# Two mixers inside one layer: which of them runs beside which projections

**Profiler page.** How to read it: one execution, slowest core, us unless ns; L and a number is a source line. 1 busy time by engine, 2 the same in 40 slices (tenths; PEclk the granted TensorE clock), 3 DMA queues, 4 the chain that set the end, 5 groups by cost and what they waited for, 6 DMA issues and landing times.

```text
span 1595.2 us, 24714 instructions
## 1 busy us (share of the span) xinstructions
PE 1541.8 (97%) x8723; PEld 1336.9 (84%) x8723; DVE 1251.6 (78%) x1455; ACT 1081.7 (68%) x1387; POOL 124.9 (8%) x111
## 2 busy tenths in 40 slices
PE   9999999999999999999999999999999999999993
PEld 8888899999988878887887887887887887887883
DVE  4588655554457757998998999999999998999995
ACT  5366554443447646887887887887787887787884
POOL 0015000000003501001001001001001001002001
PEclk9999999999999999999999999999999999999997
DMA  7531335355333179999999999999999999999961
GB/s 280 207 117 54 104 117 199 111 199 197 139 126 115 45 283 343 385 371 352 390 378 361 390 371 363 388 372 362 391 378 355 391 370 356 394 387 350 396 250 64
DMA packets 193213, 446.69 MB, mean 280 GB/s; under 512 B 7559, under 2 KB 9892, under 8 KB 193140
## 3 DMA queue, kind: packets, MB, share of 16 engines
q1 hardware_dynamic: 187616, 430.01, 73.5%
q0 software_dynamic: 5056, 15.31, 2.7%
q10 hardware_dynamic: 468, 0.40, 0.1%
HBM read 438.98 MB, written 8.81 MB: 281 GB/s over the span
## 4 chain that ended last, share of the span: by engine, by line
PE 87%; DVE 6%; ACT 3%; issue 2%; DMA 1%; POOL 0%; DVEq 0%; SPq 0%; POOLq 0%; ACTq 0%
PE bank L746 80%; PE bank L1078 2%; PE bank L843 1%; DVE w_lo L462 1%; PE bank L871 1%; DMA ring<-in_w_in_dram 1%; ACT w_hi L1424 1%; DVE w_lo L1800 1%; DVE tiles L1635 0%; PE bank L734 0%; DVE tiles L1519 0%; PE bank L818 0%; PE bank L718 0%; PE bank L703 0%; DVE expert_hT_lo L1892 0%
## 5 line engine op out<-in xcount | busy, mean ns | idle before, releaser
L1800 DVE TENSOR_TENSOR w_lo<-ring,w_hi 128x1024 fp32r<-128x1024 f32 x675 | 810.6, 1223 | 85.0 <-ACT w_hi L1424 54.9
L1424 ACT CAST w_hi<-ring 128x1024 fp32r<-128x1024 f32 x675 | 708.6, 1055 | 156.2 <-PE bank L746 155.5
L746 PE MATMUL bank<-w_hi,xg_hi 128*128 128x512 f32 x896 | 355.2, 396 | 3.5 <-DVE w_lo L1800 2.6
L746 PE MATMUL bank<-w_lo,xg_hi 128*128 128x512 f32 x896 | 349.5, 390 | 0.0
L746 PE MATMUL bank<-w_hi,xg_lo 128*128 128x512 f32 x896 | 349.0, 390 | 0.0
L462 DVE TENSOR_TENSOR w_lo<-ring,w_hi 128x1024 fp32r<-128x1024 f32 x138 | 175.3, 1273 | 141.1 <-ACT w_hi L455 141.0
L746 PE MATMUL bank<-x_hi,w_hi 128*128 128x272 f32 x864 | 253.9, 294 | 7.5 <-ACT vtok L1206 4.5
L746 PE MATMUL bank<-x_lo,w_hi 128*128 128x272 f32 x864 | 249.8, 289 | 0.0
L746 PE MATMUL bank<-x_hi,w_lo 128*128 128x272 f32 x864 | 249.4, 289 | 0.0
L746 PEld LDWEIGHTS bank<-w_hi,xg_hi 128*128 128x128 f32 x896 | 168.3, 188 | 42.8 <-DVE w_lo L1800 9.0
L746 PEld LDWEIGHTS bank<-w_lo,xg_hi 128*128 128x128 f32 x896 | 168.1, 188 | 35.9
(11 more groups left out here) (269 smaller groups left out, 1411.5 us busy)
## 6 DMA issues: line engine op xcount, KB each, us to landing
ring<-in_moe_w_dram SPq DMA_DIRECT2D x338, 1024.0 KB, 7.4
ring<-in_w_in_dram SPq DMA_DIRECT2D x14, 2048.0 KB, 8.5
ring<-in_dense_w_dram SPq DMA_DIRECT2D x14, 2048.0 KB, 7.9
ring<-in_w_out_dram SPq DMA_DIRECT2D x4, 2048.0 KB, 7.8
y_rows<-expert_y POOLq DMA_DIRECT2D x16, 256.0 KB, 3.8
ring<-in_dense_w_dram SPq DMA_DIRECT2D x2, 1536.0 KB, 7.0
ring<-in_dense_w_dram SPq DMA_DIRECT2D x2, 1024.0 KB, 5.4
y_rows<-tiles POOLq DMA_DIRECT2D x3, 512.0 KB, 9.6
```

The lines of the kernel that those rows point to most:

```text
L746: i = pe.matmul(out, *((w, x) if w_first else (x, w)), start=start and k == 0 and p == 0, stop=stop and k == len(pairs) - 1 and p == 2)
L1424: act.copy(WH[:, (len(UNITS) + m) % NW, :], src).then_inc(hi_ready, 1)
L1800: dve.tensor_tensor(WL[:, i, :], src, WH[:, i, :].bitcast(F32), ALU.subtract).then_inc(lo_ready, 1)
```

**Starting point.**

- time, median of 3: 1603.06 us (1599.8 to 1605.39)
- profiled execution: 1597.02 us, span 1595.2 us
- TensorE busy: 1541.8 us, 97% of the span
- VectorE busy: 1251.6 us, 78%
- ScalarE busy: 1081.7 us, 68%
- GpSimd busy: 124.9 us, 8%
- mean DMA rate: 280 GB/s
- layer 0: end of the last projection: 144.3 us
- layer 1: end of the last projection: 529.6 us
- layer 1: first output product: 561.16 us

**Task.**

```python
u = rmsnorm(h, norm_mix[l])
proj = u @ w_in[l]                                   # 1024 -> 3584
hq, hf, hv, hg, dq, dk, dv = split(proj, 512)
# recurrence (4 heads of 128)
log_f = logaddexp(log(lb), log1p(-lb) + log_sigmoid(hf)); k = -expm1(log_f)
S_new = exp(b_end) * S + (k * exp(b_end - b)).T @ hv
o     = (silu(hq) * exp(b)) @ S + decayed_causal_scores(silu(hq), k) @ hv
o_hg  = rmsnorm(o, hg_norm_w) * silu(hg)
# differential attention (4 heads, two maps each)
p     = softmax(dq @ dk.T / 8 + bias)
o_da  = rmsnorm((p[0] - lam * p[1]) @ dv, da_subln_w) * (1 - lam_init)
h = h + concat(o_hg, o_da) @ w_out[l]
h = h + (swiglu(rmsnorm(h)) if l == 0 else moe(rmsnorm(h)))
```

**Modification.** The seven blocks are projected in one list of 28 steps, `hf`, `hq`, `dq`, `dk`, `dv`, `hv`, `hg`. The recurrent gates and all eight levels run from step 4 to step 21, beside `hq`, `dq`, `dk` and `dv`. The attention units begin at step 18; what is left of them in layer 0 comes behind the last step. State and recurrent output are computed at steps 25 and 27. The mixed heads go to `w_out` with the recurrent ones first. The levels have their own rotation of PSUM banks, the level scores, states and key tokens have other places in SBUF, and the filler matmuls between the levels, the output and the norms are gone.

```diff
-ORDER1 = ["dq", "dk", "dv"]
-ORDER2 = ["hf", "hq", "hv", "hg"]
-MIX_ORDER = (4, 5, 6, 7, 0, 1, 2, 3)
+ORDER = ["hf", "hq", "dq", "dk", "dv", "hv", "hg"]
+STEPS = [(s, j) for s in ORDER for j in range(4)]
+MIX_ORDER = (0, 1, 2, 3, 4, 5, 6, 7)
...
-AT_VT = 12
-AT_KT = 13
+AT_REL = 3
 AT_LEVEL = 13
+AT_KT = 16
+AT_UNIT = 18
+AT_DV = 20
+AT_HV = 24
+AT_STATE = 25
+AT_O = 27
...
-LEVEL_BANKS = (3, 4, 5, 7)
...
+    banks = [3 + n % 5 if v <= 4 else 6 + n % 2 for n, (v, _) in enumerate(tasks)]
...
@@ TensorE
-                for i in range(16):
-                    project(l, ORDER2[i // 4], i % 4)
-                    if i < len(units):
-                        score(i)
-                    if 0 <= i - 2 < len(units):
-                        weights_t(i - 2)
-                    if 0 <= i - 3 < len(units):
-                        weigh_v(i - 3)
...
+                for i, (s, j) in enumerate(STEPS):
+                    project(l, s, j)
...
-                    if i >= AT_LEVEL:
+                    if 0 <= i - AT_LEVEL < len(LEVELS):
                         level_scores(i - AT_LEVEL)
...
+                    if 0 <= i - AT_UNIT < len(units):
+                        score(i - AT_UNIT)
...
+                    attention(i - AT_UNIT)
+                    if i == AT_STATE:
...
+                    if i == AT_O:
+                        pe.wait_ge(lv_drained, lv0 + len(levels))
+                        pe.wait_ge(qb_ready, l + 1)
...
+                for u in range(len(STEPS) - AT_UNIT, len(units) + 3):
+                    if u < len(units):
+                        score(u)
+                    attention(u)
+                    if u == len(STEPS) - AT_UNIT:
+                        mean_squares(l, MIX_ORDER[0:4])
...
-                for v in range(16 - AT_LEVEL, len(LEVELS)):
-                    if v == len(LEVELS) - 1:
-                        keep_clock(8)
-                    level_scores(v)
-                keep_clock(5)
...
-                keep_clock(5)
                 mean_squares(l, MIX_ORDER[4:8])
@@ ScalarE
+                for u in range(len(STEPS) - AT_UNIT, len(units) + 3):
+                    if u < len(units):
+                        exps(u)
+                    attention(u)
+                    if u == len(STEPS) - AT_UNIT:
+                        sigmoid_of_tmp(1, 0)
+                        inverse_roots(l, MIX_ORDER[0:4])
+                        sigmoid_of_tmp(1, 1)
+                        sigmoid_of_tmp(1, 2)
                 act.wait_ge(av_drained, av0 + len(units) // HEADS)
                 act.activation(MS_DA[:, :, o0:T], ODA[:, :, o0:T], ACT.Square).then_inc(mix_sq, 1)
...
+                inverse_roots(l, MIX_ORDER[4:8])
                 mix_halves(l, MIX_ORDER[0:4])
...
-                inverse_roots(l, MIX_ORDER[4:8])
                 mix_halves(l, MIX_ORDER[4:8])
```

More of the change, by code:

```diff
@@ L90, in level_tasks, with level_banks, level_drains @@
             if LEVELS[v] * 2 <= SEG[s][1]]
+def level_banks(layer):
+    tasks = level_tasks(layer)
+    banks = [3 + n % 5 if v <= 4 else 6 + n % 2 for n, (v, _) in enumerate(tasks)]
+    drains = [max([m + 1 for m in range(n) if banks[m] == banks[n]], default=0) for n in range(len(tasks))]
+    return banks, drains
+def level_drains(layer, bank):
+    return max(n + 1 for n, b in enumerate(level_banks(layer)[0]) if b == bank)
 def general_tasks():
@@ L98, in general_tasks @@
             order.append(("ssq", 2))
[L99 to L105, removed]
-        for i in range(16):
-            order.append(("proj", l, ORDER2[i // 4], i % 4))
-            if i == AT_VT:
-                order += [("vt", l, "hv", g) for g in range(3)]
+        for i, (s, j) in enumerate(STEPS):
+            order.append(("proj", l, s, j))
+            if l == 0 and i == AT_REL:
+                order += [("rel", h) for h in range(HEADS)] + [("xT", c) for c in range(DC)]
             if i == AT_KT:
                 order += [("kt", l, g) for g in (0, 1)]
-        order += [("state", l, g) for g in (0, 1)]
+            if i == AT_DV:
+                order += [("vt", l, "dv", g) for g in range(3)]
+            if i == AT_HV:
+                order += [("vt", l, "hv", g) for g in range(3)]
+            if i == AT_STATE:
+                order += [("state", l, g) for g in (0, 1)]
+            if i == AT_O:
+                order += [("o", l, g) for g in segs_out(l)]
         order += [("ms", l, c) for c in MIX_ORDER[0:4]]
@@ L136, in prefix_slots @@
     for l in (0, 1):
-        slots += [("w_in", (l, s)) for s in ORDER1 + ORDER2]
+        slots += [("w_in", (l, s)) for s in ORDER]
         slots += [("w_out", (l, half)) for half in (0, 1)]
@@ L163, in prefix_units @@
     for l in (0, 1):
-        for s in ORDER1 + ORDER2:
+        for s in ORDER:
             units += [(SLOT_OF[("w_in", (l, s))], "cols", j, HW, ("proj", l, s, j)) for j in range(JC)]
@@ L765, in ready @@
                         pe.wait_ge(u_ready, DC + c + 1)
-                product(("proj", l, s, j), range(DC), ready if (s, j) == (ORDER1[0], 0) else None)
+                product(("proj", l, s, j), range(DC), ready if (s, j) == STEPS[0] else None)
             def mean_squares(l, heads):
@@ L792, in _ @@
                     sum_squares(2)
[L793 to L806, removed]
                 units = attention_units(l)
@@ L813, in score @@
                     kn = q0 + qn
-                    if units0 + i > 0:
+                    if i == 0:
+                        pe.wait_ge(lv_drained, lv0 + max(level_drains(l, b) for b in (3, 4, 5)))
+                        if l == 0:
+                            pe.wait_ge(bias_in, 16)
+                    else:
                         pe.wait_ge(biased, units0 + i)
@@ L872, in level_scores, with attention @@
                         ins.then_inc(lv_full, 1)
[L874 to L877, removed]
-                    project(l, ORDER2[i // 4], i % 4)
-                    if i < len(units):
-                        score(i)
-                    if 0 <= i - 2 < len(units):
-                        weights_t(i - 2)
-                    if 0 <= i - 3 < len(units):
-                        weigh_v(i - 3)
-                    if i == AT_VT:
-                        drained(pe, ("proj", l, "hv", JC - 1))
-                        to_tokens(l, "hv", HV, 1)
+                def attention(u):
+                    if 0 <= u - 2 < len(units):
+                        weights_t(u - 2)
+                    if 0 <= u - 3 < len(units):
+                        weigh_v(u - 3)
+                for i, (s, j) in enumerate(STEPS):
+                    project(l, s, j)
+                    if l == 0 and i == AT_REL:
+                        pe.wait_ge(rel_rep, 1)
+                        for h in range(HEADS):
+                            task = ("rel", h)
+                            bank_free(task)
+                            fin(pe.matmul(gbank(task)[:, 0:RELW], RELB[:, h, :], ONEHOT, start=True, stop=True), task)
+                        for c in range(DC):
+                            turn_input("xT", c, lambda t: ident[:, :] if t < 2 else ident[0:META, 0:META])
                     if i == AT_KT:
@@ L911, in _ @@
-                mean_squares(l, MIX_ORDER[0:4])
+                    if 0 <= i - AT_UNIT < len(units):
+                        score(i - AT_UNIT)
+                    if i == AT_DV:
+                        drained(pe, ("proj", l, "dv", JC - 1))
+                        to_tokens(l, "dv", DV, 0)
+                    if i == AT_HV:
+                        drained(pe, ("proj", l, "hv", JC - 1))
+                        to_tokens(l, "hv", HV, 1)
+                    attention(i - AT_UNIT)
+                    if i == AT_STATE:
+                        for g in (0, 1):
+                            tn = SEG[g][1]
+                            task = ("state", l, g)
+                            drained(pe, ("kt", l, g))
+                            drained(pe, ("vt", l, "hv", g))
+                            bank_free(task)
+                            for h in range(HEADS):
+                                ins = pe.matmul(gbank(task)[:, h * P:(h + 1) * P], KTOK[0:tn, g, h * P:(h + 1) * P],
+                                                vtok[0:tn, 1, g, h * P:(h + 1) * P], start=True, stop=True)
+                            fin(ins, task)
@@ new lines, in _ @@
+                    if i == AT_O:
+                        pe.wait_ge(lv_drained, lv0 + len(levels))
+                        pe.wait_ge(qb_ready, l + 1)
+                        for g in segs_out(l):
+                            t0, tn = SEG[g]
+                            task = ("o", l, g)
+                            drained(pe, ("vt", l, "hv", g))
+                            if g > 0:
+                                drained(pe, ("state", l, g - 1))
+                            bank_free(task)
+                            for h in range(HEADS):
+                                o = gbank(task)[:, h * P:h * P + tn]
```

(122 more changed lines are left out.)

163 lines of the change are left out of this document (37 added, 126 removed).

**After the run.** Change in run time: +1.9%.

The changed kernel took 1632.15 us (median of 4, 1630.56 to 1636.1), the kernel before 1602.99 us on the same chip: ratio 1.0192, 95% interval 1.0176 to 1.0209. It is 29 us slower. The profiled execution took 1631.78 us against 1597.02.

What follows compares the result with a forecast made beforehand. TensorE was taken to bound both mixers: layer 0 gives back 5 us and layer 1 10, each pays 13, so 11 lost; 4 to 6 us of saved waits leave about plus 6. With clock risk: 1610 us, range 1597 to 1621.

Steps and rivals of the forecast that it cites:

- slower: Whole kernel: slower by over 0.3%, chance 0.56; within 0.3% had 0.27, faster by over 0.3% had 0.17.
- TensorE's time beside the projections is paid in full: Both mixers: TensorE hardly waits under the projections, so every matmul moved there costs its full time.
- the moved products at 13 us a layer: Projections: levels and states add 14 to 15 us, less some 2 for four small attention units; each layer pays 13.
- The new tails: Last projection to first output product: ScalarE sets about 26 us against 31 in layer 0, 21.5 against 31.5 in layer 1.
- spreading attention and gates would save TensorE 4 to 6 us of waits: Projections: attention and gates crowded on VectorE; spreading them saves 4 to 6 us of TensorE's waits over both layers.
- a lower clock would cost 1 to 4 us in a layer: Output products: TensorE almost idle 5 to 8 us twice; a 0.50 clock meeting them costs 1 to 4 us a layer.
- The row by which the forecast argued: Router stage: granted clock was 0.50, half of 2.4 GHz, which the forecast took to follow a quiet stretch of TensorE.
- the removed filler is what costs the clock: Tails: with 4.5 us of clock-keeping filler gone from layer 0's, TensorE is almost idle 5 to 8 us twice.

**Why the prediction was wrong.**

The kernel became 29 us slower, and 1610 us, a range of 1597 to 1621 and "slower" had been forecast: the direction was right, the size was far off.

**The main cause.** The change took work out of two tails (the time from a layer's last projection to its first output product) and put it where TensorE is the limit, and there the stages grew by more than the moved work. In the profiles the projections of the two layers grew by 21.3 and 22.4 us, 43.7 together, and the tails shrank by only 1.5 and 9.7 us. Of the 43.7 us, 10.7 are time in which TensorE newly stood without work, some 14 are, as an estimate, its lower clock, and 18.9 are left for the moved products. The products less what the tails gave back are then 8 us. The rest is waits and clock, which the forecast had with the wrong sign or next to nothing.

Runs bear this out in part. With filler matmuls alone put into the changed kernel's tails it took 1617.8 us instead of 1632.2: by the ratios 10 us and by the medians 14 us of the 29 went, and the mean clock, 0.971 to 0.976 without it, was 0.982 to 0.987. Some 17 us remain at a clock like that of before (0.985 to 0.993). With most of the level products (levels 3 to 7 of 8) issued a second time, that filled kernel took 20.5 to 23.6 us more, and TensorE's waits beside the projections stayed as long as they were (8.6 us in layer 0): the added products do not slip into the waits, so products and waits are both paid for.

**That TensorE's time beside the projections is paid in full: right.** The same doubled products made those stages 21.7 us longer, for 20.5 us of products. In the kernel before, the same doubling cost 11.0 us by the medians, and made the two tails 14.7 us longer. But about 5 us of that difference are a lower clock in layer 0, as an estimate (0.93 over 155.9 us against 0.96 over 141.7), so that it is no clean measure of what the old tails hid. The forecast put the moved products at 13 us a layer; the stages leave 18.9 for both.

**The new tails, forecast at 26 us against 31, and 21.5 against 31.5, set by ScalarE: right in kind and nearly in length, too hopeful in layer 0.** They were 28.0 and 21.75 us. Matmuls added to them, which also raised the clock there, left them almost as long (27.7 and 20.4 us). The last attention unit did wait behind the gate's sigmoid and the first roots; these ended 15 us after the last projection, as forecast, but the second roots at 27 and not at 23. Up to the first output product the old tails had taken 29.4 and 31.4 us, so layer 0 gave back 1.5 us and not 5. The 31 of the forecast ran on into the first output products, which came at 173.72 us and flowed without a break from 178.23. In that next stage TensorE's time without work fell by another 1.2 us (3.6 to 2.4).

**That spreading attention and gates would save TensorE 4 to 6 us of waits: this step failed, with the wrong sign.** TensorE's time without work beside the projections rose by 10.7 us (4.3 to 8.6 and 3.9 to 10.3). What the forecast looked at came true: in layer 0 the two waits of before, 2.4 us for ScalarE's copy of value tokens and 1.9 us for VectorE's softmax, are gone. It did not ask what would meet in the new order. The last levels now meet the first attention units: two level products in each layer wait 3.9 us for VectorE's masked copy out of a PSUM bank, and two turns to tokens wait 3.8 us for a ScalarE copy that is queued behind an attention unit's exponentials. In layer 0, ahead of the exponentials that hold up the first of these, ScalarE was idle for 5.57 us, waiting for VectorE, so that there the order in its queue and not its load holds the copy back. A dependence that VectorE met in a tail, where it held up a chain, now holds up the engine that bounds the stage. Against the forecast this term is 15 to 17 us off, more than the range was wide on that side.

**That a lower clock would cost 1 to 4 us in a layer, behind the tails: this step failed too, in place and in size.** Behind and in the tails a lower clock did come, and there the filler brought back 4.1 us in both layers together. But the forecast put nothing at all for the clock beside the projections, and there it was 0.94 and 0.96 on average where the kernel before had 1.00: an estimated 14 us of full clock in the profiled execution. The clock was 0.50 from 182 to 194 us, when TensorE had almost nothing to do, from 41 to 51 us, and near the 2 us waits of the last levels (116 to 120, 518 to 522 and 528 to 533 us). The page "TensorE: Matmul & The Clock Gate" of the Trainium skill, section "HAM oscillation — how this bites in real kernels", says that waits between groups of matmuls let the clock be throttled again, so that the next group starts at the low level; the trace agrees at 182 to 194 us, with 0.50 against 1.00 in the tail of the kernel before.

The stretch from 41 to 51 us is of another kind, as TensorE was busy throughout: there the change runs eight turned chunks of the input in a row behind four bias products. Spread two by two between projection steps the dip was gone; moved to the same place in the kernel before, they brought one (0.54 over 36 to 46 us). The time moved little in both, 3.4 us less and 2.4 us more, and neither is clear of noise. The row by which the forecast argued, 0.50 in the router stage of the kernel before, doesn't show a clock that falls after quiet either: TensorE was never idle there for over 1.3 us, and it was in a run of small products (8 columns each) when the clock fell near 594 us.

**That the removed filler is what costs the clock: only half a cause.** The kernel before without this filler took 1602.3 us against 1600.9 (ratio 1.0015, 0.9998 to 1.0032), and its layer 0 tail 29.42 us against 29.44, at a clock of 1.00. Here filler was free to remove where real matmuls filled the tail; the change removed both.

Two things are open. One is how the last 17 us divide between new waits and moved products. The stages give 10.7 us of waits and 8 us of products (43.7 less 10.7 of waits and 14.1 of clock is 18.9, less 11.2 us of tail), but no run took the new waits away alone, by another order on VectorE and ScalarE or by more than the two PSUM banks that the last levels now have. The other is why filler in the tails brought back more than the 4.1 us that lie there and behind. About 5 us of the 14 in the profiles are a stretch of half clock from 17 to 27 us that comes in some executions of either kernel or its variants; for the 4.0 us in layer 1's projections the runs show no reason.

**What to carry to other kernels.**

Moving work out of a tail pays only if the engine that it runs on has room where it goes. To price a move, double that work once in the old place and once in the new one and compare stage by stage, at the same clock. When two chains swap places, look for what now meets at their seam, above all for a small copy that the bounding engine waits for and that is queued behind work which itself waits. When a tail is emptied of matmuls, put filler into its waits or count the clock into the price.

**What the runs showed of the hardware that was not expected.**

- The clock also fell while TensorE counted as busy without a break: in the kernel before with the turned inputs moved up, 36 to 46 us has 10.00 of 10 us busy, 40 matmuls and a clock of 0.54. Ahead of the fall stand eight matmul records with 33 rows of 128 (33.6 to 36.5 us), and from 36.5 us turns of the input in blocks of 128x128 and 16x16. Spread over four steps of the changed kernel, the turns ran at 1.00. A busy share of 100% doesn't show that the clock holds. Nor does the number of matmuls alone, as their sizes differ: in the kernel before 5 us held 28 at 1.00 (580 to 585 us) and 26 at 0.50 (595 to 600 us). Read the granted clock itself.
- The same instructions at the start ran at 0.50 from about 17 to 27 us in some executions and at 1.00 in others, of either kernel or its variants: the profiled start was 24.29 us in the changed kernel and 20.91 us with filler later on, 20.97 us in the kernel before and 23.75 us with its filler removed later on. A difference of 3 us at the start between two profiled executions of such kernels says nothing about a change.
- Filler in the tails went with a higher mean clock in four executions of four (0.982 to 0.987 against 0.971 to 0.976), and in the profiled one with fewer dips ahead of the tails as well. A part of that is the dip at the start, which comes and goes without it; what links the rest is not known.
